# Down projection of a SwiGLU block in seven products of halves, on a two-layer encoder trunk

### What is the reference?

```python
D_MODEL = 1024
SEQ = 512
D_FF = 2816
FFN_RES = 0.5
...
def swiglu(x, w_gate, w_up, w_down):
    return (jax.nn.silu(x @ w_gate) * (x @ w_up)) @ w_down
...
    for layer in range(DEPTH):
        x = x + FFN_RES * swiglu(rmsnorm(x, ffn1_norm[layer]), ffn1_w_gate[layer],
                                 ffn1_w_up[layer], ffn1_w_down[layer])
        h = rmsnorm(x, mix_norm[layer])
...
        x = x + FFN_RES * swiglu(rmsnorm(x, ffn2_norm[layer]), ffn2_w_gate[layer],
                                 ffn2_w_up[layer], ffn2_w_down[layer])
```

### Which lines change?

The blocks 0 and 1, and 2 and 3, are put together in pairs, each with 1024 hidden columns and so a 1024x1024 part of the down weights. Each pair gets a unit "S" of seven products of halves, with 14 weight pieces loaded and summed as in a unit U. The order becomes tail, U0, U1, U2, S0, U3, U4, S1, D0; the last chunk D0 keeps the tail and block 4, six k-tiles, as plain products. GpSimd makes the four sums of a pair's hidden values (`h_parts`), in the places where their low parts go later; ScalarE and VectorE split them. Five sums of products are added to x straight from PSUM by VectorE while the unit goes on (`product_add`, `sum_out`), with parts of the seven left in the bank for later products to accumulate on; two products are copied out by ScalarE and added to x by GpSimd (`product_out`). The second half of the hidden products of blocks 2 and 4, which VectorE made, goes to GpSimd as for the other blocks.

```diff
-    UNITS = [("U", 0), ("U", 1), ("U", 2), ("D", 0), ("U", 3), ("U", 4), ("D", 1)]
-    BLOCKS, CHUNKS_D = 5, 2
+
+    UNITS = [("U", 0), ("U", 1), ("U", 2), ("S", 0), ("U", 3), ("U", 4), ("S", 1), ("D", 0)]
+    BLOCKS, SEVENS = 5, 7
+
+    TURNED = {1: 0, 2: 1, 4: 2, 5: 3}
+    SUMMED = {2: 0, 5: 1}
+    FINISHED = {0: 2, 1: 4}
...
+    PLACE_2, PLACE_37, PLACE_65, PLACE_1 = 0, 4, 8, 12
+    CHUNK_TILES = {0: [20, 16, 18]}
+    CHUNK_PLACES = {0: [PLACE_1, PLACE_37, PLACE_37 + 2]}
...
+    H_F32 = {"A11": (PLACE_65, 0), "A21": (PLACE_65, 1), "A12": (PLACE_37, 0), "A22": (PLACE_37, 1)}
+    H_SUM = {"X3": (PLACE_37, 0), "X7": (PLACE_37, 1), "X6": (PLACE_65, 0), "X5": (PLACE_65, 1)}
+    H_ORDER = ("X7", "X3", "X6", "X5")
...
+            def h_parts(f, p, step):
+
+                to, a, b, op = (("X7", h_f32("A11"), h_f32("A21"), ALU.subtract), ("X5", h_f32("A22"), h_f32("A21"), ALU.subtract),
+                                ("X6", h_sum("X5"), h_f32("A11"), ALU.add), ("X3", h_sum("X6"), h_f32("A12"), ALU.subtract))[step]
+                made = 4 * (2 * f + p)
+                pool.wait_ge(hf_ready, 16 * f + 8 * p + (8 if step else 4))
+                if step:
+                    pool.wait_ge(hx_made, made + step)
+                pool.tensor_tensor(h_sum(to), a, b, op).then_inc(hx_made, 1)
+
+            def product_out(n, second, b):
+
+                pool.wait_ge(ev_copied, 4 * n + 2 * second + b + 1)
+                if n % 2:
+                    pool.wait_ge(s_added, 12 * n)
+                to = rows_block(2 * second + b, 1)
+                pool.tensor_tensor(to, to, q7s[1][:, b, :], ALU.add).then_inc(ev_added, 1)
...
+                if q in SUMMED:
+                    h_parts(f, SUMMED[q], 0)
+                if kind == "S":
+                    for b in range(2):
+                        product_out(n, 0, b)
                 for kp in range(2):
                     pool.wait_ge(t2_ready, 2 * u + kp + 1)
                     pool.dma_start(place(pair_c, kp), place(pair_b, kp), accum_op=ALU.add).then_inc(t4_landed[kp], 16)
                     from_b12(pair_a, kp).then_inc(t1_landed[kp], 16)
+                if kind == "S":
+                    for b in range(2):
+                        product_out(n, 1, b)
+                if q in SUMMED:
+                    for step in range(1, 4):
+                        h_parts(f, SUMMED[q], step)
...
+                if i in (0, 2):
+                    act.activation(h_full[:, PLACE_65 - PLACE_37 + j, :], src[:, :], ACT.Copy).then_inc(hf_ready, 1)
+                    act.activation(h1_hi[:, j, :], src[:, 0:HALF], ACT.Copy).then_inc(hhi_ready, 1)
+                    return
+                if i in (1, 3):
+                    act.activation(h_full[:, j, :], src[:, :], ACT.Copy).then_inc(hf_ready, 1)
+                place = (PLACE_1 if i is None else PLACE_37 if i == 4 else PLACE_2) + j
+                act.activation(h_hi[:, place, :], src[:, :], ACT.Copy).then_inc(hhi_ready, 1)
...
+            def h_sum_hi(f, p, name):
+
+                act.wait_ge(hx_made, 4 * (2 * f + p) + H_MADE[name])
+                act.activation(h_half(h_hi, *H_SUM[name]), h_sum(name), ACT.Copy, scale=-1.0 if name == "X6" else 1.0)\
+                    .then_inc(hshi_ready, 1)
...
+                        if (s, b) == (5, 1) and summed is not None:
+                            h_sum_hi(f, summed, "X7")
+                        if (s, b) == (6, 1) and summed is not None:
+                            h_sum_hi(f, summed, "X3")
+
+            def sum_unit(f, q, i):
+
+                at_, n, a = UNIT_AT[f][q], 2 * f + i, role(f, q, "A")
+                for s in range(7):
+                    if s in (2, 4):
+                        for b in range(2):
+                            act.wait_ge(unit_done, at_ + 2 * s)
+                            if s == 2:
+                                act.wait_ge(h_turned, tile_no(f, 2 * i + 1, 3) + 1)
+                            else:
+                                act.wait_ge(ev_added, 4 * n + 2)
+                            act.activation(q7s[1][:, b, :], bank[a[b]][:, :], ACT.Copy, scale=-0.5).then_inc(ev_copied, 1)
+                    for b in range(2):
+                        split_hi(at_ + 2 * s + b + 2)
+                        if (s, b) == (1, 1):
+                            h_sum_hi(f, i, "X6")
+                        if (s, b) == (2, 1):
+                            h_sum_hi(f, i, "X5")
+                        if i and s == 3:
+                            hidden(f, None, b)
+                        if i and s in (5, 6):
+                            hidden(f, 4, 2 * (s - 5) + b)
...
+            def h_sum_lo(f, p, name):
+
+                hi, lo = raws(h_half(h_hi, *H_SUM[name])), h_half(h_lo, *H_SUM[name])
+                dve.wait_ge(hshi_ready, 4 * (2 * f + p) + H_ORDER.index(name) + 1)
+                if name == "X6":
+                    dve.scalar_tensor_tensor(lo, h_sum(name), -1.0, hi, ALU.mult, ALU.subtract).then_inc(hslo_ready, 1)
+                else:
+                    dve.tensor_tensor(lo, h_sum(name), hi, ALU.subtract).then_inc(hslo_ready, 1)
+
+            def product_add(n, piece, banks, half, j, before):
+
+                for b in range(2):
+                    dve.wait_ge(unit_done, piece)
+                    if before:
+                        dve.wait_ge(s_added, 12 * n + before + b)
+                    to = rows_block(2 * half + b, j)
+                    dve.scalar_tensor_tensor(to, bank[banks[b]][:, :], 0.5, to, ALU.mult, ALU.add).then_inc(s_added, 1)
+            def sum_out(f, q):
+
+                n, z, end = 2 * f + UNITS[q][1], role(f, q, "Z"), UNIT_AT[f][q] + 14
+                for half in range(2):
+                    for b in range(2):
+                        dve.wait_ge(unit_done, end)
+                        dve.wait_ge(ev_added, 4 * n + 2 * half + b + 1)
+                        to = rows_block(2 * half + b, 1)
+                        dve.scalar_tensor_tensor(to, bank[z[b]][:, :], -0.5, to, ALU.mult, ALU.add).then_inc(s_added, 1)
...
+            def sum_unit(f, q, i):
+
+                at_, n, block = UNIT_AT[f][q], 2 * f + i, FINISHED[i]
+                pair_a, pair_b = raw_pair(f, q)[:2]
+                z, a, second = (role(f, q, r) for r in "ZAB")
+                for s in range(7):
+                    if s == 5:
+
+                        product_add(n, at_ + 10, z, 1, 0, 0)
+                    for b in range(2):
+                        split_lo(at_ + 2 * s + b + 2)
+                        if s == 0:
+                            block_before(f, block, b)
+                        if s == 1:
+                            hidden1(f, block, b)
+                        if (s, b) == (1, 1):
+                            product_add(n, at_ + 2, z, 0, 0, 0)
+                        if s == 2:
+                            t2 = raw[:, 2 * pair_b + b, :]
+                            dve.tensor_tensor(t2, t2, raw[:, 2 * pair_a + b, :], ALU.add).then_inc(t2_ready, 1)
+                        if (s, b) == (3, 0):
+                            product_add(n, at_ + 6, second, 0, 0, 1)
+                        if i and s == 3:
+                            hidden(f, None, b)
+                        if (s, b) == (3, 1):
+                            h_sum_lo(f, i, "X6")
+                        if (s, b) == (4, 0):
+                            h_sum_lo(f, i, "X5")
+                        if i and s in (5, 6):
+                            hidden(f, 4, 2 * (s - 5) + b)
+                        if (s, b) == (6, 0):
+                            product_add(n, at_ + 12, a, 1, 0, 5)
...
+            def still_part(kind, s, k, b):
 
                 name = ORDER[s]
+                if kind == "S":
+                    left, right = slice(b * P, (b + 1) * P), slice(HALF + b * P, HALF + (b + 1) * P)
+                    if name == "P1":
+                        return h1_hi[:, k, left], h1_lo[:, k, left]
+                    place, ts = {"P3": (PLACE_37, left), "P2": (PLACE_2, left), "P7": (PLACE_37, right),
+                                 "P6": (PLACE_65, left), "P4": (PLACE_2, right), "P5": (PLACE_65, right)}[name]
+                    return h_hi[:, place + k, ts], h_lo[:, place + k, ts]
...
+                    if kind == "S":
+
+                        if s == 0:
+                            pe.wait_ge(hlo_ready, tile_no(f, 2 * i, 3) + 1)
+                        if s == 1:
+                            pe.wait_ge(hslo_ready, 4 * n_sum + 2)
+                        if s == 2:
+                            pe.wait_ge(hlo_ready, tile_no(f, 2 * i + 1, 3) + 1)
+                        if s == 3:
+                            pe.wait_ge(ev_copied, 4 * n_sum + 2)
+                        if s == 4:
+                            pe.wait_ge(s_added, 12 * n_sum + 2)
+                            pe.wait_ge(hslo_ready, 4 * n_sum + 3)
+                        if s == 5:
```

(112 more changed lines are left out.)

107 lines of the change are left out of this document (43 added, 64 removed).

### What did one profiled run look like?

How to read it: one execution, slowest core, us unless ns; L and a number is a source line. 1 busy time by engine, 2 the same in 40 slices (tenths; PEclk the granted TensorE clock), 3 DMA queues, 4 the chain that set the end, 5 groups by cost and what they waited for, 6 DMA issues and landing times.

```text
span 1795.6 us, 21414 instructions
## 1 busy us (share of the span) xinstructions
PE 1781.8 (99%) x8255; PEld 1462.6 (81%) x8255; DVE 1084.3 (60%) x1236; ACT 855.5 (48%) x1225; POOL 323.0 (18%) x288
## 2 busy tenths in 40 slices
PE   9999999999999999999999999999999999999999
PEld 7888888888668888888888888888888888888887
DVE  5775375378855777457447773673556367753752
ACT  7554254248764755245346552552322275542541
POOL 0330030029850122012001200210113002200300
PEclk9999999999999999999999999999999999999999
DMA  6666366222113576356326762762233336763661
GB/s 184 148 153 175 71 153 175 71 71 82 59 36 118 100 185 162 105 125 170 104 71 142 159 169 71 155 173 71 82 106 95 110 74 145 157 172 70 156 173 47
DMA packets 144593, 217.54 MB, mean 121 GB/s; under 512 B 8096, under 2 KB 59500, under 8 KB 144492
## 3 DMA queue, kind: packets, MB, share of 16 engines
q1 hardware_dynamic: 116940, 153.24, 26.4%
q0 software_dynamic: 27520, 62.92, 20.5%
q10 hardware_dynamic: 32, 0.01, 0.0%
HBM read 193.08 MB, written 2.10 MB: 109 GB/s over the span
## 4 chain that ended last, share of the span: by engine, by line
PE 90%; DVE 4%; ACT 2%; DMA 1%; POOL 1%; issue 1%; SPq 0%; DVEq 0%; ACTq 0%; POOLq 0%
PE bank L1733 28%; PE bank L1735 28%; PE bank L1734 28%; PE bank L1819 2%; PE bank L1745 1%; DMA raw<-raw 1%; DVE w_lo L1220 1%; DVE conv L1479 1%; POOL conv L701 1%; ACT w_hi L793 1%; ACT tap_prod L1034 1%; PE bank L2115 0%; PE bank L2131 0%; DMA x<-in_x 0%; DVE neg_max L1628 0%
## 5 line engine op out<-in xcount | busy, mean ns | idle before, releaser
L1220 DVE TENSOR_TENSOR w_lo<-raw,w_hi 128x1024 fp32r<-128x1024 f32 x444 | 584.9, 1317 | 526.7 <-ACT w_hi L793 525.8
L793 ACT ACTIVATE w_hi<-raw 128x1024 fp32r<-128x1024 f32 x444 | 470.6, 1060 | 722.5 <-PE bank L1735 677.3
L1733 PE MATMUL bank<-w_hi,xg_hi 128*128 128x512 f32 x800 | 315.3, 394 | 1.0 <-DVE w_lo L1220 0.9
L1735 PE MATMUL bank<-w_hi,xg_lo 128*128 128x512 f32 x800 | 311.9, 390 | 0.0
L1734 PE MATMUL bank<-w_lo,xg_hi 128*128 128x512 f32 x800 | 311.3, 389 | 0.0
L1733 PE MATMUL bank<-w_hi,h_hi 128*128 128x512 f32 x704 | 275.7, 392 | 0.0
L665 POOL DMA_DIRECT2D raw<-in_ffn_w_up x80 | 109.3, 1366 | 918.2 <-DVE w_lo L1220 917.9
L1735 PE MATMUL bank<-w_hi,h_lo 128*128 128x512 f32 x704 | 274.2, 389 | 0.0
L1734 PE MATMUL bank<-w_lo,h_hi 128*128 128x512 f32 x704 | 273.9, 389 | 0.0
L1733 PE MATMUL bank<-w_hi,s_hi 128*128 128x512 f32 x480 | 188.0, 392 | 0.0
L1735 PE MATMUL bank<-w_hi,s_lo 128*128 128x512 f32 x480 | 186.8, 389 | 0.0
(11 more groups left out here) (226 smaller groups left out, 2072.8 us busy)
## 6 DMA issues: line engine op xcount, KB each, us to landing
raw<-in_ffn_w_down SPq DMA_DIRECT2D x88, 512.0 KB, 4.7
raw<-in_ffn_w_gate SPq DMA_DIRECT2D x80, 512.0 KB, 4.5
raw<-in_ffn_w_up POOLq DMA_DIRECT2D x80, 512.0 KB, 7.2
raw<-in_ffn_w_up SPq DMA_DIRECT2D x40, 512.0 KB, 5.5
raw<-raw POOLq DMA_DIRECT2D x40, 512.0 KB, 7.4
raw<-in_od_w_in SPq DMA_DIRECT2D x24, 512.0 KB, 3.7
raw<-in_ev_w_in SPq DMA_DIRECT2D x20, 512.0 KB, 3.8
raw<-in_ffn_w_gate SPq DMA_DIRECT2D x16, 256.0 KB, 2.9
```

The source lines that it names most:

```text
L793: act.activation(w_hi[:, stage(n), :], raw[:, one.slot, :], ACT.Copy).then_inc(whi_ready, 1)
L1220: dve.tensor_tensor(w_lo[:, stage(n), :], raw[:, pieces[n].slot, :], raws(w_hi[:, stage(n), :]), ALU.subtract)\
L1733: pe.matmul(dst, a[0], b[0], start=start, stop=False, skip_group_check=more)
L1735: return pe.matmul(dst, a[1], b[0], start=False, stop=stop, skip_group_check=more)
```

### What were the times without the change?

| what | before |
|---|---|
| time, median of three | 1796.77 us |
| the profiled execution | 1797.43 us, its span 1795.6 us |
| TensorE (PE) busy | 1781.8 us, 99% |
| VectorE (DVE) busy | 1084.3 us, 60% |
| ScalarE (ACT) busy | 855.5 us, 48% |
| GpSimd (POOL) busy | 323.0 us, 18% |
| granted TensorE clock | 1.00 over the span |
| down projection's matmuls, 128x512 | 3 groups of 704 |
| HBM read | 193.08 MB |

### Faster or slower?

Change in run time: +2.1%.

The changed kernel takes 1834.05 us, the median of four runs (1833.28 to 1834.81), against 1796.92 us: 1.0206 times the time before, with a 95% interval of 1.0188 to 1.0224. It is 37 us slower, where 24 us faster was forecast.

The account below looks back on a forecast made before the run. The prediction took TensorE, busy for 99% of the span, to set the time. Saving 43.5 us of matmuls gave 1753 us perfectly fed; 20 us back for VectorE's delays made 1773 us, range 1755 to 1794.

Parts of the forecast that it names:

- Saving 192 matmuls, 43.5 us: On TensorE, each pair of hidden blocks takes 168 products instead of 192; eight pairs save 43.5 us, all on the critical path.
- GpSimd arithmetic shuts VectorE out: A VectorE weight split of 1.21 us lasted 3.68 us beside two GpSimd products of 3.03 us together.
- Where the lock would hurt: Second unit of each pair: three GpSimd sums in a row are not quite absorbed; 1.5 us for each of eight units.
- The sum of VectorE's load: Second unit of each pair: 30.2 us already busy, 12 of GpSimd sums, 2.6 of low parts, 45 us in 39.8.
- A new unit costs 1 us: Eight new units: 14 splits, eight adds into x and four GpSimd adds come near their 38 us; 1 us allowed each.
- the 20 us allowed for everything: Time given back: 1.5 us for each of eight summing units and 1 us for each of eight new ones.
- The way to slower that was named: VectorE never gets between the three sums: chains 8 us, new units 4 us each, 96 against 43.5, about 1849 us; slower 0.09.
- VectorE's own added work: Rival in the follow-up forecasts: this work and X6's low part's place would cost the same without GpSimd arithmetic; no chance given.

### Why was the prediction wrong?

The main cause of the slower time: GpSimd's new arithmetic (32 sums of hidden values of 128x1024 and 32 additions of 128x512 to x) locks VectorE out. VectorE was then too late with what TensorE waits for, in every one of the eight new units, and TensorE's clock fell behind the waits. With nearly all of that arithmetic cut away and every other instruction kept, the kernel took 1768.1 us instead of 1834.05. The order on VectorE is the second cause: one product of a new unit, P6, waits for the low part of one sum of hidden values, X6. With that low part also moved two weight splits earlier, the kernel took 1759.4 us. (A weight split is VectorE's making of the low part of a 128x1024 piece of weights.)

- **Saving 192 matmuls, 43.5 us: right.** Freed of most of the lock and of the order, the changed kernel came to 1759.4 us, 38 us below the time before it, against a price of the matmuls alone of 1753 us. TensorE was busy 1739.3 us there, and 1781.8 - 43.5 = 1738.3 was due.
- **GpSimd arithmetic shuts VectorE out: right as a mechanism.** In the changed kernel a weight split that takes 1.2 us alone lasted 6.0 us beside two products and one sum of GpSimd. This is true of VectorE's operations with both inputs in SBUF: two additions with one input in PSUM, in the middle of a 6.8 us stretch of GpSimd sums, took 1.27 us together, as they do without it. The Trainium skill says the same in "SBUF — State Buffer", section "Who interferes with whom": a VectorE instruction with two SBUF inputs contends with a GpSimd instruction that reads SBUF. The trace agrees, with 6.0 us against 1.2.
- **Where the lock would hurt: wrong, at a price that was near by luck.** The forecast saw the stall at the three sums in a row that GpSimd makes in the second unit of each pair, and allowed 1.5 us for each such unit. TensorE did not wait at those three sums (in the first pair it was busy 10.00 of 10 us in both stretches from 140 to 160 us), since VectorE got a split in between two sums, at 2.2 to 2.8 us. It waited earlier in the unit, 1.9 us in each of the eight, where the first sum comes right behind two products that were there before, for a split that took 6.0 us. The sum of VectorE's load, 30.2 + 12 + 2.6 = 45 us in 39.8, counted the whole length of the sums as lost: in the 40 us that hold them VectorE was busy 33.7. The splits beside the sums show some 4.9 us of delay against 12.6 us of sums, an estimate from 6.00 against the 3.68 us of a split beside two products alone, and 2.76 and 2.23 against 1.21.
- **A new unit costs 1 us: this is the term that failed.** The prediction saw that VectorE's load comes near the length of a new unit, and gave no working for the 1 us. Each new unit cost 4.9 us of waits. In the first of them TensorE waited 0.57 and 1.11 us for splits and 3.36 us for the low part of X6, which stands behind eight weight splits in VectorE's order. The waits for splits came from the backlog that the sums left: with the sums alone cut to 64 of 1024 columns, all of TensorE's waits for splits fell from 26.5 to 1.3 us, and the kernel took 1790.2 us. The wait at P6 did not: it fell from 29.2 us over the eight units to 25.1, to 12.8 with the additions to x cut as well, and vanished with the order changed. So it comes from GpSimd's work in the new unit itself and from the order on VectorE. Over the kernel, waits of 29.2 us at P6 and 24.3 us more for splits stand against the 20 us allowed for everything.
- **The price of a wait: a term that was missing.** The sum counted a wait as its own length. Behind a wait of 3.36 us the matmuls started 0.43 us apart instead of 0.227, so TensorE ran at the lower of its two levels, 1.2 instead of 2.4 GHz, for the first six of them or so. TensorE's busy time shows 27.8 us more than the matmuls left over should need. With the waits at P6 filled by 13 matmuls each whose results nobody reads, the kernel took 1818.0 us instead of 1834.05, and the granted clock rose from 0.987 to 0.998.
- **The way to slower that was named** (each new unit 4 us, each chain of sums 8 us) had the new units nearly right, at 4.9 us of waits, and the chains wrong, at 1.9 us. It left out the clock, and was given too small a chance.

VectorE's own added work is the weaker rival. It was the same with the GpSimd arithmetic cut away, when 66 us went of the 81 that lie between 1834.05 and 1753. Moving the four sums of each pair to VectorE added 39 us to its work and made the kernel 29.8 us faster than the changed one, 1804.25 us. Another rival is that GpSimd, with more to do, hands on its sums or issues its transfers late. The trace of the changed kernel speaks against it: from 148.8 us to behind the wait at P6 VectorE went from one instruction to the next without a gap, and ScalarE had taken up the sum X6 by 166.0 us, 14.7 us before VectorE came to it.

With X6's low part two splits earlier and nothing else changed, the kernel took 1809.3 us, 24.8 us less than 1834.05; with most of the lock gone the same move was worth 8.7 us. The shares of lock and order can't be added, 66 + 24.8 against 74.7 together, since both act on the wait at P6. Whether the last 6 us are added work or traffic was not tried.

### What carries over to other kernels?

GpSimd's elementwise work is not free room beside a busy VectorE: it can hold VectorE as long as it lasts wherever VectorE reads two SBUF tensors. Its full length is the upper bound of the cost, and here the sums cost VectorE less than half of theirs, so look at which instructions of VectorE fall beside it, and in which stage; a stage in which VectorE falls behind hands its backlog on to the next. Then look in VectorE's order for the piece that TensorE waits for directly, and set it ahead of weight splits that are needed later. Price a wait of TensorE at more than its length: here 53.5 us of added waits came with 27.8 us of slower matmuls.

### What did the hardware show that was not expected?

- All eight idle times of 3.3 to 4.0 us were followed by about 3 us at half pace, in one place (at 1111.8 us) by about 6. Of the eight waits of 1.9 us, four were followed by a fall of the clock (the one at 253.8 us by eight starts about 0.43 us apart) and four were not (the one at 126.3 us); with nearly all the new GpSimd arithmetic cut away, and eight waits of at most 1.8 us at P6, it stayed at 1.000 over the whole span.
- GpSimd seems to be held up too: its 128x1024 sums took 2.9 us each for the first two of a pair and 3.3 us for the last two, which alternate with VectorE's splits. Two additions of 128x512 to x took 3.6 to 4.3 us where two products of that size took 3.0. How much of that is VectorE's doing is not shown.
- A VectorE instruction that waits for the lock is counted as busy: the weight splits' busy time rose by 135 us, while 48 more splits at 1.21 us are 58 us. The other 77 us look like work on the page, and are waiting by this reckoning: with nearly all the new GpSimd arithmetic cut away, the same 492 splits took 58 us less (662.0 against 720.3).
